# Gated DeltaNet inverse: the untransposed 64-row block made at level 32, and narrower waits of the scan

### Which function is being tuned?

```python
m_kk = jnp.where(strict, jnp.einsum('nbhid,nbhjd->nbhij', kb, kc) * decay, 0.0)
a_mat = m_kk + jnp.eye(L, dtype=m_kk.dtype)
rhs = jnp.concatenate([vc * bc[..., None], kb * jnp.exp(gam)[..., None]], axis=-1)
sol = lax.linalg.triangular_solve(a_mat, rhs, left_side=True, lower=True, unit_diagonal=True)
...
def step(S, inp):
    wv, wk, qkx, qd, kd, gl = inp
    u = wv - jnp.einsum('bhld,bhde->bhle', wk, S)
    o = jnp.einsum('bhld,bhde->bhle', qd, S) + jnp.einsum('bhlj,bhje->bhle', qkx, u)
    S = S * gl[..., None, None] + jnp.einsum('bhld,bhle->bhde', kd, u)
    return S, o
```

### Which lines change?

Level 32 of the inverse makes, beside the transposed block, the untransposed one with the same two operands in exchanged roles; VectorE spreads the 32-row diagonal blocks into `DM` (step `y`), ScalarE copies the new block there, and the step `turn` is gone from TensorE and ScalarE. The scan's r.8 waits for the unit keys only; its u and s wait for the inverse, the values and the keys of their own third. The lists are written anew.

```diff
 TURN = {
     "pe": turn("""
-        r.8 gram.1 k.0.0 gram.2 gram.0 k.0.1 k.0.2 u.8 qb s.8 k.0.3 u.0 k.1.0 ...
...
-        z.5.2 qa s.4 norm_k.0 v.2.1 r.5 e.5.1 e.5.2 e.5.0 u.5 v.2.2 s.5 turn.1 norm_k.1 r.6 turn.0 z.6.1 turn.2
-        u.6 norm_k.2 norm_q s.6 z.6.2 e.6.1 z.6.0 r.7 vt.0 v.2.3 vt.1 u.7 vt.2 kt.0 s.7 qk e.6.2 e.6.0 kt.2 kt.1"""),
+        gram.2 gram.1 gram.0 r.8 qb u.8 k.0.0 k.0.1 s.8 k.0.2 u.0 k.0.3 rep.1 rep.0 s.0 k.1.0 ...
...
+        s.5 qa norm_k.0 norm_k.1 r.6 norm_k.2 z.5.1 e.5.0 u.6 norm_q v.2.0 s.6 z.6.0 e.5.1 e.5.2 r.7 vt.2 v.2.1
+        vt.1 u.7 z.6.2 z.6.1 kt.0 s.7 vt.0 kt.1 v.2.2 e.6.0 e.6.2 e.6.1 kt.2 v.2.3 qk"""),
     "act": turn("""
...
-        place_v.1 turn.1 log_k.1 turn.0 rows.1 turn.2 u.6 log_k.2 norm_q rows.2 e.6.1 norm_k u.7 rows.0
-        decayed_k.0 decay.1 e.6.2 e.6.0 decayed_k.2 decayed_k.1 decay.2 decay.0 out.7 place_v.2 qa high_v"""),
...
+        norm_q rows.0 e.5.1 e.5.2 norm_k rows.2 u.7 decay_q place_v.1 rows.1 decayed_k.0 decayed_k.1 qa e.6.0
+        e.6.2 e.6.1 decay.2 decayed_k.2 decay.1 place_v.2 decay.0 high_v out.7"""),
     "dve": turn("""
...
-        z.4.2 z.4.1 z.4.0 conv_k.2 conv_k.3 t.5.1 s.3 r.4 t.5.0 t.5.2 x.2 z.5.1 z.5.0 s.4 z.5.2 x.1 r.5 x.0 s.5
-        r.6 z.6.1 s.6 z.6.2 z.6.0 r.7 beta_v.0 decay.1 beta_v.1 beta_v.2 qk s.7 decay.2 decay.0"""),
...
+        t.4.0 r.4 conv_k.2 z.4.1 z.4.0 z.4.2 conv_k.3 t.5.0 s.4 t.5.2 r.5 y.0 z.5.2 z.5.0 x.0 t.5.1 s.5 r.6 x.1
+        x.2 y.2 z.5.1 s.6 z.6.0 y.1 r.7 beta_v.2 beta_v.1 z.6.1 z.6.2 decay.0 beta_v.0 decay.2 decay.1 s.7 qk"""),
...
@@ scan, TensorE
                     if n == "r" and c == NC:
-                        for step in prep_slots(h)[-3:]:
-                            pe.wait_ge(PB.took(step), PB.nth(step))
+                        pe.wait_ge(unitk.sem, unitk.upto((h,)))
...
+                    if c in (NC, 0, 3):
+                        third_of = {"r": [], "u": [("e", h, LEVELS - 1, c // 3)] + [("vt", h, 0)] * (c == 0),
+                                    "s": [("kt", h, c // 3)]}[n]
+                        for step in third_of:
+                            pe.wait_ge(PB.took(step), PB.nth(step))
...
                     if n == "s" and c >= NP:
+                        if c == NC:
+                            pe.wait_ge(PB.took(("qk", h)), PB.nth(("qk", h)))
@@ prepare, TensorE
                     elif name == "z":
-                        pe.wait_ge(PB.took(("turn", h, t)), PB.nth(("turn", h, t)))
+                        pe.wait_ge(PB.took(("e", h, LEVELS - 2, t)), PB.nth(("e", h, LEVELS - 2, t)))
...
-                            elif name == "turn":
-                                ins = pe.transpose(bank[0:H, half], e[0:H, c * L:c * L + H], ident[0:H, 0:H])
...
+                                if name == "e":
+
+                                    r1, o = slice(QB, HB), slice(i * QB, i * QB + QB)
+                                    ins = pe.matmul(bank[r1, o], E32[r1, c, :], Z[r1, c, :], start=True, stop=True)
@@ prepare, ScalarE
                         if l == LEVELS - 2:
-                            act.wait_ge(spread.sem, spread.upto((h, t)))
+                            act.wait_ge(spread.sem, max(spread.upto((n, h, t)) for n in ("x", "y")))
...
+                            r = slice(QB, HB)
+                            ins = act.activation(chunks(third(DM, t)[r])[:, :, 0:QB], chunks(PB.bank(slot)[r, 0:3 * QB], QB),
+                                                 ACT.Copy)
                             ins.then_inc(PB.took(slot), 1)
...
-                    elif name == "turn":
-                        slot = ("turn", h) + x
-                        act.wait_ge(PB.full(slot), PB.nth(slot))
-                        act.activation(chunks(third(DM, x[0]))[0:H, :, 0:H], chunks(PB.bank(slot)[0:H, 0:3 * H], H),
-                                       ACT.Copy).then_inc(PB.took(slot), 1)
@@ prepare, VectorE
+                    elif name == "y":
+
+                        t = x[0]
+                        dve.wait_ge(dm.sem, dm.upto((h, LEVELS - 2, t)))
+                        out = chunks(third(DM, t))[0:HB, :, 0:HB].rearrange("p c (q x) -> p c q x", x=QB)
+                        dve.tensor_tensor(out, D32[0:HB, 3 * t:3 * t + 3, :].unsqueeze(2).to_broadcast([HB, 3, 2, QB]),
+                                          QM[0:HB, 0:2].unsqueeze(1).unsqueeze(3).to_broadcast([HB, 3, 2, QB]),
+                                          ALU.mult).then_inc(spread.sem, 1)
```

More of the change, by code:

```diff
@@ L105 @@
     "pe": turn("""
-        r.8 gram.1 k.0.0 gram.2 gram.0 k.0.1 k.0.2 u.8 qb s.8 k.0.3 u.0 k.1.0 rep.1 rep.0 s.0 k.1.1 r.1 k.1.2
-        k.1.3 k.2.0 k.2.1 k.2.2 u.1 v.0.0 z.3.2 z.3.1 z.3.0 s.1 k.2.3 v.0.1 r.2 e.3.1 e.3.0 e.3.2 u.2 v.0.2 s.2
-        v.0.3 z.4.1 z.4.2 z.4.0 r.3 v.1.0 v.1.1 u.3 e.4.1 e.4.0 e.4.2 v.1.2 s.3 v.1.3 r.4 v.2.0 u.4 z.5.1 z.5.0
-        z.5.2 qa s.4 norm_k.0 v.2.1 r.5 e.5.1 e.5.2 e.5.0 u.5 v.2.2 s.5 turn.1 norm_k.1 r.6 turn.0 z.6.1 turn.2
-        u.6 norm_k.2 norm_q s.6 z.6.2 e.6.1 z.6.0 r.7 vt.0 v.2.3 vt.1 u.7 vt.2 kt.0 s.7 qk e.6.2 e.6.0 kt.2 kt.1"""),
+        gram.2 gram.1 gram.0 r.8 qb u.8 k.0.0 k.0.1 s.8 k.0.2 u.0 k.0.3 rep.1 rep.0 s.0 k.1.0 k.1.1 r.1 k.1.2 u.1
@@ L111 @@
+        k.1.3 s.1 k.2.0 r.2 k.2.1 k.2.2 u.2 k.2.3 s.2 z.3.1 z.3.2 z.3.0 v.0.0 r.3 v.0.1 u.3 e.3.0 e.3.1 e.3.2 s.3
+        v.0.2 v.0.3 r.4 z.4.1 z.4.0 z.4.2 v.1.0 u.4 v.1.1 e.4.2 e.4.0 s.4 v.1.2 r.5 z.5.0 z.5.2 e.4.1 u.5 v.1.3
+        s.5 qa norm_k.0 norm_k.1 r.6 norm_k.2 z.5.1 e.5.0 u.6 norm_q v.2.0 s.6 z.6.0 e.5.1 e.5.2 r.7 vt.2 v.2.1
+        vt.1 u.7 z.6.2 z.6.1 kt.0 s.7 vt.0 kt.1 v.2.2 e.6.0 e.6.2 e.6.1 kt.2 v.2.3 qk"""),
     "act": turn("""
-        u.8 tap_v out.8 place_k.0 u.0 rep.0 rep.1 place_q decay_q place_k.1 own u.1 high_k place_k.2 e.3.2 e.3.1
@@ L113 @@
-        u.2 e.3.0 tap_k silu_v u.3 place_v.0 e.4.1 silu_q e.4.0 e.4.2 silu_k u.4 log_k.0 e.5.1 u.5 e.5.2 e.5.0
-        place_v.1 turn.1 log_k.1 turn.0 rows.1 turn.2 u.6 log_k.2 norm_q rows.2 e.6.1 norm_k u.7 rows.0
-        decayed_k.0 decay.1 e.6.2 e.6.0 decayed_k.2 decayed_k.1 decay.2 decay.0 out.7 place_v.2 qa high_v"""),
+        tap_v own u.8 place_q out.8 u.0 rep.0 place_k.0 rep.1 u.1 u.2 place_k.1 place_k.2 high_k tap_k u.3 e.3.2
+        e.3.1 e.3.0 silu_v place_v.0 u.4 silu_q e.4.2 e.4.0 silu_k u.5 e.4.1 log_k.0 log_k.1 log_k.2 e.5.0 u.6
@@ L116 @@
+        norm_q rows.0 e.5.1 e.5.2 norm_k rows.2 u.7 decay_q place_v.1 rows.1 decayed_k.0 decayed_k.1 qa e.6.0
+        e.6.2 e.6.1 decay.2 decayed_k.2 decay.1 place_v.2 decay.0 high_v out.7"""),
     "dve": turn("""
-        r.8 own gram.1 gram.2 gram.0 diagonal sum s.8 rep conv_v.1 s.0 row.1 row.2 row.3 row.4 row.5 r.1 row.6
-        row.7 spread first_t conv_v.2 z.3.0 z.3.2 s.1 z.3.1 conv_q r.2 conv_v.3 t.4.1 t.4.2 s.2 t.4.0 conv_k.1 r.3
-        z.4.2 z.4.1 z.4.0 conv_k.2 conv_k.3 t.5.1 s.3 r.4 t.5.0 t.5.2 x.2 z.5.1 z.5.0 s.4 z.5.2 x.1 r.5 x.0 s.5
@@ L120 @@
-        r.6 z.6.1 s.6 z.6.2 z.6.0 r.7 beta_v.0 decay.1 beta_v.1 beta_v.2 qk s.7 decay.2 decay.0"""),
+        own gram.2 gram.1 gram.0 r.8 diagonal sum s.8 rep conv_v.1 conv_q s.0 row.1 r.1 row.2 row.3 row.4 s.1
+        row.5 row.6 r.2 row.7 spread first_t conv_v.2 s.2 z.3.0 z.3.1 z.3.2 r.3 conv_v.3 conv_k.1 t.4.1 s.3 t.4.2
+        t.4.0 r.4 conv_k.2 z.4.1 z.4.0 z.4.2 conv_k.3 t.5.0 s.4 t.5.2 r.5 y.0 z.5.2 z.5.0 x.0 t.5.1 s.5 r.6 x.1
+        x.2 y.2 z.5.1 s.6 z.6.0 y.1 r.7 beta_v.2 beta_v.1 z.6.1 z.6.2 decay.0 beta_v.0 decay.2 decay.1 s.7 qk"""),
@@ L121 @@
     "pool": turn("""
-        identity.3.0 identity.3.1 identity.3.2 identity.4.0 identity.4.1 identity.4.2 low_k unit_q decayed_q
-        unit_k low_v"""),
+        identity.3.0 identity.3.1 identity.3.2 identity.4.0 identity.4.1 low_k identity.4.2 unit_q unit_k
+        decayed_q low_v"""),
 }
@@ L126 @@
     "pe": turn("""
[L127 to L135, removed]
+        gram.1 r.8 gram.0 gram.2 fill.0.0 fill.0.1 fill.0.2 fill.0.3 fill.1.0 u.8 fill.1.1 fill.1.2 s.8 fill.1.3
+        fill.2.0 fill.2.1 fill.2.2 u.0 fill.2.3 fill.3.0 s.0 rep.0 fill.3.1 r.1 rep.1 qb u.1 fill.3.2 fill.3.3 s.1
@@ new lines @@
+        fill.4.0 fill.4.1 fill.4.2 r.2 fill.4.3 fill.5.0 u.2 fill.5.1 fill.5.2 fill.5.3 s.2 z.3.0 z.3.2 z.3.1 r.3
+        fill.6.0 fill.6.1 u.3 fill.6.2 fill.6.3 s.3 e.3.0 e.3.2 e.3.1 fill.7.0 r.4 fill.7.1 fill.7.2 u.4 z.4.0
+        z.4.1 z.4.2 s.4 fill.7.3 fill.8.0 r.5 fill.8.1 e.4.1 e.4.0 e.4.2 fill.8.2 u.5 fill.8.3 fill.9.0 s.5 z.5.1
+        z.5.2 z.5.0 fill.9.1 r.6 fill.9.2 fill.9.3 u.6 fill.10.0 fill.10.1 s.6 e.5.2 e.5.0 e.5.1 r.7 fill.10.2
+        fill.10.3 u.7 kt.1 fill.11.0 fill.11.1 s.7 vt.2 kt.2 fill.11.2 fill.11.3 fill.12.0 norm_q z.6.0 z.6.1
@@ L136 @@
+        fill.12.1 fill.12.2 vt.0 z.6.2 e.6.1 e.6.0 e.6.2 fill.12.3 vt.1 fill.13.0 qk fill.13.1 kt.0"""),
     "act": turn("""
[L137 to L140, removed]
+        fill.0 u.8 out.8 fill.1 tap_v u.0 own rep.0 rep.1 fill.2 u.1 fill.3 u.2 fill.4 fill.5 u.3 e.3.0 e.3.2
@@ L141 @@
```

(39 more changed lines are left out.)

### What did one profiled run look like?

How to read it: one execution, slowest core, us unless ns; L and a number is a source line. 1 busy time by engine, 2 the same in 40 slices (tenths; PEclk the granted TensorE clock), 3 DMA queues, 4 the chain that set the end, 5 groups by cost and what they waited for, 6 DMA issues and landing times.

```text
span 889.2 us, 20793 instructions; the slowest of 8 cores (878.6 to 889.2 us)
## 1 busy us (share of the span) xinstructions
PE 829.0 (93%) x8709; PEld 778.1 (88%) x8709; DVE 419.2 (47%) x1027; ACT 379.9 (43%) x939; POOL 124.8 (14%) x169
## 2 busy tenths in 40 slices
PE   4698999989989999999999999899999999999996
PEld 3598988888869899898989889799897999999996
DVE  0867340044657666786856667465224321110004
ACT  4841462135554736656463755625244102110023
POOL 2112034022121111313111120100010010000000
PEclk9899999999989999999999999999999999999998
DMA  9111175350120201211011100475793687896880
GB/s 265 60 49 48 59 196 173 117 151 25 50 50 28 74 28 50 79 49 49 27 57 52 56 24 3 125 261 160 237 326 126 212 270 241 287 284 222 287 211 26
DMA packets 36277, 113.30 MB, mean 127 GB/s; under 512 B 4104, under 2 KB 11152, under 8 KB 35800
## 3 DMA queue, kind: packets, MB, share of 16 engines
q1 hardware_dynamic: 31992, 107.31, 38.0%
q10 hardware_dynamic: 4192, 4.65, 2.3%
HBM read 109.17 MB, written 2.77 MB: 126 GB/s over the span
## 4 chain that ended last, share of the span: by engine, by line
PE 83%; ACT 5%; DVE 4%; DMA 3%; issue 3%; POOL 2%; SPq 0%; ACTq 0%; DVEq 0%; POOLq 0%
PE bank L1197 20%; PE bank L1920 18%; PE bank L360 6%; PE bank L1264 5%; PE bank L630 5%; PE bank L652 3%; PE bank L1223 2%; PE bank L1226 2%; PE bank L1309 2%; PE bank L1228 2%; PE bank L1246 2%; PE bank L1342 1%; PE bank L1339 1%; PE bank L671 1%; ACT k_decayed L1496 1%
## 5 line engine op out<-in xcount | busy, mean ns | idle before, releaser
L1197 PE MATMUL bank<-h_hi,w_lo 128*128 128x344 f32 x384 | 136.6, 356 | 0.0
L1197 PE MATMUL bank<-h_lo,w_hi 128*128 128x344 f32 x384 | 124.5, 324 | 0.0
L1197 PE MATMUL bank<-h_hi,w_hi 128*128 128x344 f32 x384 | 124.1, 323 | 0.0
L1920 PE MATMUL bank<-normed,late_block 128*128 128x136 f32 x640 | 75.1, 279 | 1.2 <-DVE normed L2235 0.7
L1920 PEld LDWEIGHTS bank<-normed,late_block 128*128 128x128 f32 x640 | 74.4, 190 | 1.8 <-DVE normed L2235 0.9
L1197 PEld LDWEIGHTS bank<-h_hi,w_lo 128*128 128x128 f32 x384 | 74.1, 193 | 1.3 <-issue 0.2
L1197 PEld LDWEIGHTS bank<-h_lo,w_hi 128*128 128x128 f32 x384 | 74.1, 193 | 1.0 <-issue 0.2
L1197 PEld LDWEIGHTS bank<-h_hi,w_hi 128*128 128x128 f32 x384 | 73.6, 192 | 0.0
L1920 PE MATMUL bank<-u_squared,late_block 128*128 128x136 f32 x512 | 59.5, 279 | 0.0
L1920 PEld LDWEIGHTS bank<-u_squared,late_block 128*128 128x128 f32 x512 | 59.4, 190 | 0.0
L1437 ACT ACTIVATE u<-bank 128x128 f32<-128x128 f32 x72 | 20.0, 277 | 83.4 <-PE bank L1226 82.6
(11 more groups left out here) (368 smaller groups left out, 1790.2 us busy)
## 6 DMA issues: line engine op xcount, KB each, us to landing
late_block<-in_blocks SPq DMA_DIRECT2D x130, 512.0 KB, 5.7
block<-in_blocks SPq DMA_DIRECT2D x49, 512.0 KB, 4.9
x<-in_x_cols SPq DMA_DIRECT2D x3, 1376.0 KB, 13.4
decays<-decay_rows ACTq DMA_DIRECT2D x21, 192.0 KB, 3.6
x_rows<-in_x_rows SPq DMA_DIRECT2D x8, 448.0 KB, 4.6
own_rows_all<-own_decay_rows SPq DMA_DIRECT2D x1, 580.0 KB
decays<-decay_rows SPq DMA_DIRECT2D x3, 192.0 KB, 4.8
x_own<-in_x_cols SPq DMA_DIRECT2D x1, 544.0 KB, 9.3
```

Of the source, the lines that this page charges most:

```text
L1197: ins = pe.matmul(bank[:, 0:GW], w[:, s, k, :], x[:, k, o], start=(k == 0 and i == 0), stop=(k == KT - 1 and i == 2))
L1920: ins = pe.matmul(bank[:, 0:OWN], w[:, k, :], rhs[:, k, :], start=(start and k == 0), stop=(stop and k == KT - 1))
```

### What were the times without the change?

| | us |
|---|---|
| median of 3 runs (lowest, highest) | 894.12 (889.34, 898.7) |
| the profiled execution, whole | 890.92 |
| its span on the slowest core, 5 | 889.2 |
| TensorE matmul busy | 829.0 (93%) |
| VectorE busy | 419.2 (47%) |
| ScalarE busy | 379.9 (43%) |
| GpSimd busy | 124.8 (14%) |
| TensorE's share of the chain that ended last | 83% |

### What was predicted before the run?

TensorE's work and standing still were taken to bound the 200 to 600 us stretch. Savings of 6.8 us of work, 10 of waits and 1 of clock made 18 us, 894.1 to 876 us, range 866 to 888 in 8 cases of 10.

### Faster or slower?

| | before | after |
|---|---|---|
| median of 5 runs, us | 894.12 | 881.09 |
| lowest of 5, us | 889.34 | 880.84 |
| span of the profiled execution, slowest core, us | 889.2 | 879.2 |
| TensorE busy in it, us | 829.0 | 818.4 |
| VectorE busy in it, us | 419.2 | 435.9 |

A forecast was written before the change was run, and what follows sets the result against it.

The forecast's parts named there:

- What bounds the stage: Between 200 and 600 us TensorE sets the pace, busy about 381 of 400 us; VectorE and ScalarE are well below that.
- TensorE's work: Head stage: 72 transposes go (8.3 us), 72 products of 32*32 come (1.5 us), leaving 6.8 us saved.
- The row of 288: Profile row of the 32*32 products already there, read as 6.2 us for 288, so 72 more cost 1.5 us.
- The waits: TensorE's stops for scaled keys (12.4 us) and v_beta (3.0 us): two thirds of 15.4 us go, about 10 us.
- The 3.0 us for v_beta: TensorE's wait at the query product for v_beta, another 3.0 us counted in the 15.4 us of waiting.
- at the Gram products: Gram products right behind qk: the rest of the 15.4 us comes back as waits for the three-bank ring.
- the distance that the new lists make: Projection, qb and Gram products stand between the last kt and its first use; part of the 10 us gain.
- The clock: The long stop at 250 us is followed by granted clock 0.84 for 10 us; fewer stops may give 1 us.
- The way to the other side: Level 32 ends late, stopping TensorE 4.3 us in each of eight heads: 907 us; slower by over 1% given 0.04.

### Why the prediction held, and where it missed

**The range and the side were right, the gain was forecast half again too large.** Forecast were 876 us (866 to 888) and 18 us of gain; measured were 881.1 us and a ratio of 0.9867, about 12 us. The main cause of what was gained: in the head stage (from the first Gram product to the last u of the scans), TensorE no longer stops for the scaled keys ahead of each scan, 12.4 us in 8 stops before and none after, and it no longer does the 72 transposes. That stage got 11.3 us shorter (439.7 to 428.4 us, mean of eight cores): 3.5 us less idle time of TensorE, 3.8 us less lost clock, 4.0 us less work. Each cause by itself was shown: with the narrow waits alone the kernel took 884.4 us against 892.5 before (0.9926), with the new level 32 alone 886.5 (0.9947). The product of the two is 0.9873, the whole change measured 0.9867.

**What bounds the stage.** TensorE's work and stops, I said, and not VectorE's or ScalarE's busy time. That held: VectorE's busy time rose from 285.8 to 301.8 us in the stage while the stage got shorter.

**TensorE's work: 8.3 us of transposes out, 1.5 us of products in, 6.8 us.** The net is about right for level 32: alone, on the old lists, it cut TensorE's time at full clock from 415.5 to 408.3 us, 7.2 us. Its price for the added products came near by luck. The row of 288 counts records, and a product leaves two, so its 6.2 us are those of 144 products; read so, 72 more would cost 3.1 us and the net would be 5.2. But the added products run beside the old ones: with level 32 alone the two groups together cover 6.3 us where the old one covered 6.2, so they cost about 0.1 us. Missed was a cost that I had not put in the sum at all: with the new lists the head stage takes 411.5 us of TensorE's time at full clock, 3.1 us more than with both parts on the old lists (408.4 us). So 4.0 us arrived. A few tenths of the 3.1 us are one filling step of the next stage that the new lists draw ahead of this stage's end (behind that end the kernel is 0.3 us shorter). Three kernels with the new lists lie between 410.7 and 412.1 us and two with the old ones and the new level 32 at 408.3 and 408.4. What in the new order costs the rest stays open.

**The waits: two thirds of 15.4 us, so 10 us.** This term was mis-sized most: idle time fell by 3.5 us (16.9 to 13.4). The 12.4 us did go, all of them. The 3.0 us for v_beta should not have been counted for each core: of the eight cores, two had it, in one stop. And more came back than I allowed for, at two places that I had not named. The level-64 product e.6 waits for the bank that VectorE's step beta_v has to free (it scales the transposed values by beta): 4.5 us in 7 stops. The scan's u of the first prompt chunk waits for VectorE's update of the sample state: 3.3 us in 6. I had looked for them at the Gram products. All this leaves a little over 5 us of saving, mean of the cores; the other 2 us came back in short stops, mostly at the products of levels 8 to 32, most of which the trace puts down to no other engine.

**Why the first of these comes.** VectorE's decay sum stands ahead of beta_v of the first third in the new list, and its first instruction takes up to 1983 ns where the median is 346 when it starts while GpSimd multiplies the keys for 2.40 us. So the bank comes free late. With beta_v set ahead of that sum, nothing else changed, the stops at e.6 were gone, idle fell from 13.4 to 10.5 us and the kernel took 877.0 us (0.9837). This pair of two engines was in none of my steps. The second shows up in every kernel measured in which the stops for the keys are gone, most with the old lists: 5.8 us in 4 stops with the narrow waits alone. VectorE updates the sample state right behind its two long steps of the diagonal sum; whether that order is the cause was not tried.

**Why the stops for the keys went.** I put it to the narrow wait and to the distance that the new lists make, without parting them. Either is enough. On the old lists the narrow wait alone removed them. On the new lists it does nothing: with the wide wait put back the kernel took 880.0 us (0.9874), and only one stop of 1.2 us came back, at the last head, behind which no Gram product follows; at the others the three Gram products ahead of the scan need the same three banks. The new lists are thus not needed: with all of the change but them the kernel took 879.3 us (0.9812, 0.9745 to 0.9879), and its head stage was 424.3 us against 428.4, profiled on another chip.

**The clock: 1 us.** It gave 3.8 us in the profiled executions: the clock that was lost in the head stage (length times one less the granted clock, summed over 40 stretches) fell from 7.3 to 3.4 us. Over the whole span and all executions the mean fell from 14.7 to 11.7 us, so about 3 us. On core 5 before, PE was busy for 8.0 of the 11.1 us from 253.1 us on, at a mean granted clock of 0.69, part of it at the lower of the two levels (1.2 GHz); after, the 20 us from 250 us on show 1.00 (2.4 GHz). The five kernels that have at most one stop for the keys lose 2.3 to 4.5 us; the two in which all eight stand (before, and level 32 alone) lose 7.3 and 9.9. The stops alone don't set it: those two have the same eight stops, and why level 32 alone loses more (18.0 against 14.7 us over the whole span) is open; and with the narrow waits alone the whole span's mean fell by only 1.1 us. The Trainium skill, "TensorE: Matmul & The Clock Gate", section "HAM oscillation — how this bites in real kernels", tells of a kernel whose clock falls again after each stop of TensorE. The rows here agree with that only in part: the low clock above came around two stops of 3.03 and 1.32 us, while the stop of 1.63 us that ended at 415 us on core 5 was followed by a granted clock of 1.00.

**The way to the other side** (a late end of level 32 that stops TensorE in each head, 907 us) did not come: level 32 alone, with spread and third copy, made no new stop at level 64, and idle went from 16.9 to 15.9 us.

### What carries over to other kernels?

Where a wide wait is narrowed and the lists are written anew in one step, test each alone: here either one removed the stops, and the one that looked like the refinement (the lists) cost almost 3 us of TensorE's time and brought a wait of its own (4.5 us in 7 stops), beside one that came in either case. Before pricing a product by a row of its kind, see how many records one product leaves and whether it will run beside others: here 72 small products beside 144 of their kind cost about 0.1 us. When a stop of a fully used engine goes, look which step next needs the same ring of banks, and set what frees a bank ahead of work that can be held up. Saved idle time can bring the clock along, so count idle, lost clock and work apart, over all cores.

### What did the runs show of the hardware?

- Products of 32x32 on different 32-row parts of TensorE overlap: 72 of them, added behind 144 of the same size in the same step, took the time that the step covers from 6.2 to 6.3 us with the lists otherwise as they were.
- A VectorE instruction that reads two operands from SBUF (the decay sum, L1621) took 1983 ns at most where its median is 346, when it came 0.7 us after the start of a GpSimd product of two SBUF operands that took 2.40 us; it ended about 0.3 us behind that product (400.48 + 1.98 us against 399.76 + 2.40 us), which is its own usual time. In the kernel before the same line shows 344 ns in the median and 2448 at most. At the start of the same 2.4 us two VectorE instructions that read a PSUM bank took 0.63 us together (360 ns is the median of one), and with the order turned round beta_v.0, which reads a bank too, took its usual 0.56 us under GpSimd's product. The Trainium skill, "SBUF — State Buffer", section "SBUF: two separate sides", states it as a lock: whichever of a VectorE instruction with two SBUF inputs and a GpSimd instruction that reads SBUF begins first holds the shared pair of ports until it ends. The trace agrees, with these numbers.
- Cores of one and the same program differ by up to 9 us in the head stage (434.7 to 443.6 us before), with the same count of instructions. Of that, 5.0 us is lost clock (3.4 us on the first of them, 8.4 on the other) and 3.3 us is idle time (15.9 and 19.2 us).
